# Weights and norm vectors laid out by partitions, branch B's bias added by VectorE

## The edit

The host lays the weights out so that each partition's data is contiguous in DRAM (`by_rows`), and gives the two norm vectors as 128x8. The loads of the projection weights become one transfer each; the queries' weights of branch B were eight. A unit is rounded with rows of 4 KB of bfloat16 written. Units 30 to 41 are cast during the first tile's gate and up matmuls, and no longer between the additions of the merge and in the output projection; the semaphores that release the units cover 6 units each. In branch B the identity matmuls go; VectorE adds a float32 table, kept for key head 0 and scaled by 1/16 for key head 1, to the scores in PSUM, one 128x512 addition for each key head, and ScalarE waits for it. `Order` gets both costs, so the order of the steps is computed anew.

```diff
@@ attention_items(): branch B
-                                  grp=grp, rows=16 if ty < 0 else 128, bias=False, nb=nbias, head_start=False,
+                                  grp=grp, rows=16 if ty < 0 else 128, bias=(ty >= 0), nb=nbias, head_start=False,
                                   tile_start=False))
                 n += 1
+                nbias += 1 if ty >= 0 else 0
@@ Order.emit
-            rd["s"] = self.run("pe", [("half", n - 1)], 0.84 if it.get("ty", -1) >= 0 else 0.41) + 0.15
+            rd["s"] = self.run("pe", [("half", n - 1)], 0.41) + 0.15
@@ build_nc
-    bwt = A.alloc("bwt", [128, 3, 2, 512], BF16)
+    bwt = A.alloc("bwt", [128, 3, 512], F32)
@@
     def scr_group(u):
-        return 0 if u < 8 else 1 if u < 18 else 2 if u < 30 else 3
-    SCR_ALL = (8, 10, 12, 12)
+        return u // 6
@@ program_tensor
-                    if blk >= 0:
-                        for g in range(2):
-                            pe.matmul(PS3[:, sbank(n, g), :], lhsT=ident[:, :], rhs=bwt[:, it["ty"], g, :],
-                                      start=True, stop=False, skip_group_check=True)
                     for g in range(2):
                         ins = pe.matmul(PS3[:rows, sbank(n, g), :].rearrange("p (r q) -> p r q", q=128),
                                         lhsT=KTb[g * 64:(g + 1) * 64, c0:c0 + rows],
-                                        rhs=QTb[T % 2][g * 64:(g + 1) * 64, :, q0:q0 + 128], start=(blk < 0), stop=True,
-                                        skip_group_check=True)
+                                        rhs=QTb[T % 2][g * 64:(g + 1) * 64, :, q0:q0 + 128], start=True, stop=True)
@@ program_vector
+                    else:
+                        ve.scalar_tensor_tensor(out=sb, in0=bwt[:, it["ty"], :], scalar=(1.0, 1.0 / 16.0)[s],
+                                                in1=sb, op0=ALU.mult, op1=ALU.add).then_inc(v_b, 1)
@@ program_gpsimd
-        po.dma_start(out=Wk[:], in_=w_in[:, 512:1024].rearrange("(c p) n -> p c n", p=128)).then_inc(d_wk, 16)
+        po.dma_start(out=Wk[:].rearrange("p c n -> p (c n)"), in_=w_k).then_inc(d_wk, 16)
...
-                for g in range(2):
-                    for r in range(4):
-                        po.dma_start(out=Wqb[:, :, r * 128 + g * 64:r * 128 + (g + 1) * 64],
-                                     in_=w_in[:, 1536 + (g * 4 + r) * 64:1536 + (g * 4 + r + 1) * 64].rearrange("(c p) d -> p c d", p=128)
-                                     ).then_inc(d_wqb, 16)
+                po.dma_start(out=Wqb[:].rearrange("p c n -> p (c n)"), in_=w_qb).then_inc(d_wqb, 16)
@@
         def cast_unit(u):
-            if u < 4:
-                wsrc = (w_ba, w_bb)[u % 2]
-                po.dma_start(out=w_scr[u].rearrange("p (c n) -> p c n", n=512),
-                             in_=wsrc[:, (u // 2) * 512:(u // 2 + 1) * 512].rearrange("(c p) n -> p c n", p=128)
-                             ).then_inc(d_scr[scr_group(u)], 16)
...
+            n = 1024 if u in (35, 41) else 2048
+            po.dma_start(out=w_scr[u][:, 0:n], in_=w_units[u][:, 0:n]).then_inc(d_scr[u // 6], 16)
@@
-            elif k == "W" and st[1] == 0 and st[3:] == (1, 1):
-                cast_unit(38 + st[2])
+            elif k == "gu" and st[1] == 0 and st[3:] == (0, 1) and st[2] < 12:
+                po.wait_ge(t_job, ring[st[:4]]["j"] + 1)
+                cast_unit(30 + st[2])
             elif k == "Y" and st[3] == 1:
                 T, f = st[1:3]
-                if T == 0:
-                    cast_unit(30 + f)
@@ program_sync
-        sp.dma_start(out=gmix[:], in_=n_mix.rearrange("(c p) -> p c", p=128), allow_slow_non_contiguous=True).then_inc(d_id, 16)
+        sp.dma_start(out=gmix[:], in_=n_mix).then_inc(d_id, 16)
...
-                sp.wait_ge(d_scr[scr_group(u)], 16 * SCR_ALL[scr_group(u)])
+                sp.wait_ge(d_scr[scr_group(u)], 16 * 6)
@@ new, on the host
+def by_rows(w):
+    return w.reshape(w.shape[0] // 128, 128, w.shape[1]).transpose(1, 0, 2).reshape(128, -1)
```

More of the change, by code:

```diff
@@ L58, in make_consts @@
     dist = np.abs(np.arange(896, dtype=np.float64)[None, :] - 384.0 - kl)
-    bw = np.zeros((128, 3, 2, 4, 128), np.float64)
+    bw = np.zeros((128, 3, 4, 128), np.float64)
     ql = np.arange(128, dtype=np.float64)[None, :]
-    for g in range(2):
-        for r in range(4):
[L63 to L69, removed]
+    for r in range(4):
+        s = 8.0 * SLOPE_B[r]
+        d0 = 128.0 + ql - kl
+        bw[:, 0, r, :] = np.where(d0 <= 128.0, -s * d0, NEG)
+        bw[:, 1, r, :] = -s * np.abs(ql - kl)
+        d2 = 128.0 + kl - ql
+        bw[:, 2, r, :] = np.where(d2 <= 128.0, -s * d2, NEG)
+    return (cst.astype(np.float32), dist.astype(np.float32), bw.reshape(128, 1536).astype(np.float32),
             np.eye(128).astype(ml_dtypes.bfloat16))
@@ L542, in build_nc @@
     meta = din("meta_tokens", [NMETA, D])
[L543 to L551, removed]
+    w_k, w_v, w_q, w_qb = [din(n, [128, 4096]) for n in ("w_k", "w_v", "w_q", "w_qb")]
+    w_kvb = din("w_kvb", [128, 2048])
+    w_units = din("w_units", [UNITS, 128, 2048])
+    w_gates = din("w_gates", [4, 128, 4096])
+    n_mix = din("norm_mix", [128, 8])
+    n_ffn = din("norm_ffn", [128, 8])
     n_fin = din("norm_final", [D])
@@ L557, in build_nc @@
     wt_d = din("wtab", [128, 896])
-    bwt_d = din("bwtab", [128, 3072], BF16)
+    bwt_d = din("bwtab", [128, 1536])
     ident_d = din("ident", [128, 128], BF16)
@@ L672, in build_nc @@
     t_first, a_first, v_first = sem("t_first"), sem("a_first"), sem("v_first")
-    d_kst, d_vst, d_qst, d_scr = sem("d_kst"), sem("d_vst"), [sem("d_qst0"), sem("d_qst1")], [sem(f"d_scr{i}") for i in range(4)]
+    d_kst, d_vst, d_qst, d_scr = sem("d_kst"), sem("d_vst"), [sem("d_qst0"), sem("d_qst1")], [sem(f"d_scr{i}") for i in range(7)]
     d_tab, d_q, d_kv = sem("d_tab"), [sem("d_q0"), sem("d_q1")], [sem("d_kv0"), sem("d_kv1")]
@@ L690, in build_nc @@
     GLAST = ring["G", 7, 7, 1]["j"]
-    first_b = min(it["grp"] for it in tiles[0] if it["br"] == "B")
+    tr_of = {}
     def block_rows(kb):
@@ L779, in program_tensor @@
                 elif kind == "QB":
-                    pe.wait_ge(d_wqb, 128)
+                    pe.wait_ge(d_wqb, 16)
             if jb["j"] >= 6:
@@ L843, in program_tensor @@
                     pe.wait_ge(v_first, count1["v"])
-                if it["br"] == "B" and it["grp"] == first_b:
-                    pe.wait_ge(d_tab, 32)
                 if it["tile_start"]:
@@ L1153, in program_vector @@
                     sb = PS3[:, sbank(it["n"], s), :]
-                    off = 384 - 128 * (it["blk"] - 4 * it["T"])
-                    ve.scalar_tensor_tensor(out=sb, in0=wtab[:, off:off + 512], scalar=-8.0 * SLOPE_A[it["h"]],
-                                            in1=sb, op0=ALU.mult, op1=ALU.add).then_inc(v_b, 1)
+                    if it["br"] == "A":
+                        off = 384 - 128 * (it["blk"] - 4 * it["T"])
+                        ve.scalar_tensor_tensor(out=sb, in0=wtab[:, off:off + 512], scalar=-8.0 * SLOPE_A[it["h"]],
+                                                in1=sb, op0=ALU.mult, op1=ALU.add).then_inc(v_b, 1)
+                    else:
+                        ve.scalar_tensor_tensor(out=sb, in0=bwt[:, it["ty"], :], scalar=(1.0, 1.0 / 16.0)[s],
+                                                in1=sb, op0=ALU.mult, op1=ALU.add).then_inc(v_b, 1)
             elif k == "v" and st[1]["last"] and st[1]["br"] == "A":
@@ L1296, in program_gpsimd @@
         po.memset(Vb[:, :, :, 64:65], 1.0).then_inc(p_ones, 1)
-        po.dma_start(out=Wk[:], in_=w_in[:, 512:1024].rearrange("(c p) n -> p c n", p=128)).then_inc(d_wk, 16)
+        po.dma_start(out=Wk[:].rearrange("p c n -> p (c n)"), in_=w_k).then_inc(d_wk, 16)
         def load_weights(k):
             if k == 0:
-                po.dma_start(out=Wkvb[:], in_=w_in[:, 2048:2304].rearrange("(c p) n -> p c n", p=128)).then_inc(d_wkvb, 16)
+                po.dma_start(out=Wkvb[:].rearrange("p c n -> p (c n)"), in_=w_kvb).then_inc(d_wkvb, 16)
@@ L1302, in load_weights @@
             elif k == 1:
-                po.dma_start(out=Wv[:], in_=w_in[:, 1024:1536].rearrange("(c p) n -> p c n", p=128)).then_inc(d_wv, 16)
+                po.dma_start(out=Wv[:].rearrange("p c n -> p (c n)"), in_=w_v).then_inc(d_wv, 16)
             elif k == 2:
-                po.dma_start(out=Wq[:], in_=w_in[:, 0:512].rearrange("(c p) n -> p c n", p=128)).then_inc(d_wq, 16)
+                po.dma_start(out=Wq[:].rearrange("p c n -> p (c n)"), in_=w_q).then_inc(d_wq, 16)
             else:
-                for g in range(2):
-                    for r in range(4):
-                        po.dma_start(out=Wqb[:, :, r * 128 + g * 64:r * 128 + (g + 1) * 64],
-                                     in_=w_in[:, 1536 + (g * 4 + r) * 64:1536 + (g * 4 + r + 1) * 64].rearrange("(c p) d -> p c d", p=128)
-                                     ).then_inc(d_wqb, 16)
```

(49 more changed lines are left out.)

## What the kernel has to compute

```python
h = rms_norm(x, norm_mix); proj = h @ w_in             # 1024 -> 4352: q, k, v of A and B, gates
# branch A: differential attention, 4 heads, all keys, bias -slope * |q - k|
attn = softmax(q1 k1 / 8 + bias) - lam * softmax(q2 k2 / 8 + bias);  y_a = rms_norm(attn @ v)
# branch B: 8 query heads on 2 key heads, keys within 128 and the meta tokens, a sink logit
bias = -slopes[g, r] * |q - k|;   s = where(|q - k| <= 128, q k / 8 + bias, -inf)
p = exp(s - m);                   y_b = (p / (sum(p) + exp(sink - m))) @ v
x = x + (sigmoid(ga) * (y_a @ w_ba) + sigmoid(gb) * (y_b @ w_bb)) @ w_out
h = rms_norm(x, norm_ffn)
x = x + (silu(h @ w_ff_gate) * (h @ w_ff_up)) @ w_ff_down
out = rms_norm(x, norm_final)                          # slopes of B: 2 ** -1 ... 2 ** -8
```

## The kernel as it stood

| | before |
|---|---|
| median of 3 runs | 2681.95 us |
| the profiled execution, its own time | 2692.48 us |
| its span in the profile (core 4; all cores 2654.5 to 2690.7) | 2690.7 us |
| PE busy | 2521.5 us (94%) |
| DVE busy | 1049.5 us (39%) |
| ACT busy | 1365.9 us (51%) |
| POOL busy | 440.7 us (16%) |
| chain that ended last, by engine | PE 82%, DMA 8%, DVE 3%, issue 2%, ACT 2%, POOL 1% |

### Its profile

The page is one execution under the profiler, slowest core; times in us unless marked ns, Lnnn a source line. Parts: engine busy times, 40 slices in busy tenths (PEclk is TensorE's granted clock), DMA queues, the critical chain, the costliest instruction groups (busy, mean ns, idle before and its releaser), DMA issues.

```text
span 2690.7 us, 50653 instructions; the slowest of 8 cores (2654.5 to 2690.7 us)
## 1 busy us (share of the span) xinstructions
PE 2521.5 (94%) x17296; PEld 1220.5 (45%) x17296; DVE 1049.5 (39%) x1899; ACT 1365.9 (51%) x2334; POOL 440.7 (16%) x596
## 2 busy tenths in 40 slices
PE   5999989899799999999999999999999999999898
PEld 2444434344344444444444444444444444444333
DVE  3333201012343454345444543453444354435532
ACT  2222246465366556656565666556655655655211
POOL 3011012012210221122112211221131122102200
PEclk9889989999899999999999999999999999999999
DMA  9966387955883363346234532543264336322542
GB/s 187 188 133 142 85 215 165 184 144 195 191 162 99 142 212 116 97 146 228 99 99 160 198 115 83 198 173 108 82 221 147 110 101 244 123 93 79 212 131 96
DMA packets 164290, 397.10 MB, mean 148 GB/s; under 512 B 23936, under 2 KB 72832, under 8 KB 159952
## 3 DMA queue, kind: packets, MB, share of 16 engines
q1 hardware_dynamic: 104304, 308.48, 35.3%
q0 software_dynamic: 59744, 85.39, 16.5%
HBM read 357.09 MB, written 88.64 MB: 166 GB/s over the span
## 4 chain that ended last, share of the span: by engine, by line
PE 82%; DMA 8%; DVE 3%; issue 2%; ACT 2%; POOL 1%; SPq 1%; DVEq 0%; ACTq 0%; POOLq 0%
PE psf L958 23%; PE psf L973 12%; PE psf L881 12%; PE psf L855 8%; PE psf L913 5%; DMA g_scr<-gst 5%; PE psf L937 4%; PE psf L925 4%; PE psf L816 2%; PE psf L789 2%; PE psf L801 2%; PE psf L813 2%; PE psf L862 2%; PE psf L865 1%; PE psf L887 1%
## 5 line engine op out<-in xcount | busy, mean ns | idle before, releaser
L1038 ACT ACTIVATE Pt<-psf,cst 128x512 bf16<-128x512 f32 x1160 | 733.8, 684 | 354.8 <-PE psf L855 351.8
L958 PE MATMUL psf<-mT,Wr 128*128 128x512 bf16 x2816 | 702.3, 381 | 8.2 <-DVE tg L1267 3.9
L1041 ACT ACTIVATE Pt<-psf 128x512 bf16<-128x512 f32 (+1 forms) x572 | 322.4, 591 | 362.3 <-DVE psf L1155 218.8
L881 PE MATMUL psf<-kvv,Pt 128*128 128x129 bf16 x5664 | 442.1, 222 | 22.8 <-DVE ybb L1198 7.3
L881 PEld LDWEIGHTS psf<-kvv,Pt 128*128 128x128 bf16 x5664 | 368.1, 98 | 187.7 <-issue 68.2
L958 PEld LDWEIGHTS psf<-mT,Wr 128*128 128x128 bf16 x2816 | 239.3, 98 | 300.0 <-issue 96.5
L973 PE MATMUL psf<-Wr,hidT 128*128 128x512 bf16 x1408 | 352.9, 380 | 0.5 <-issue 0.2
L855 PE MATMUL psf<-qt,kvk 64*128 64x512 bf16 x1416 | 277.1, 387 | 26.1 <-ACT Pt L1041 13.3
L913 PE MATMUL psf<-Zt,Wg 128*128 128x512 bf16 x1024 | 257.9, 388 | 21.6 <-ACT gst L1050 21.6
L1267 DVE SCALAR_TENSOR_TENSOR tg<-tg,psf 128x512 f32<-128x512 f32 x176 | 120.7, 686 | 308.0 <-ACT tg L1068 308.0
L1155 DVE SCALAR_TENSOR_TENSOR psf<-wtab,psf 128x512 f32<-128x512 f32 x256 | 165.0, 690 | 114.1 <-PE psf L855 113.7
(11 more groups left out here) (116 smaller groups left out, 2119.1 us busy)
## 6 DMA issues: line engine op xcount, KB each, us to landing
Wr<-w_scr SPq DMA_DIRECT2D x320, 512.0 KB, 4.2
g_scr<-gst SPq DMA_DIRECT2D x128, 256.0 KB, 5.0
sgG<-g_scr SPq DMA_DIRECT2D x64, 512.0 KB, 12.3
kvv<-v_scr POOLq DMA_DIRECT2D x16, 1032.0 KB, 8.3
xt<-x SPq DMA_DIRECT2D x32, 512.0 KB, 7.2
kvk<-k_scr POOLq DMA_DIRECT2D x16, 1024.0 KB, 5.3
h<-x SPq DMA_DIRECT2D x32, 512.0 KB, 5.6
out<-h SPq DMA_DIRECT2D x32, 512.0 KB, 3.2
```

The source lines that it names most:

```text
L881: ins = pe.matmul(PS3[:, ob, oo:oo + 129], lhsT=Pt[n % 2][:rows, s, qb * 128:(qb + 1) * 128], rhs=va, start=(it["first"] and ri % 3 == 0), ...
L958: ins = pe.matmul(bank(rbank(name)), lhsT=w[:, c * 256 + f % 2 * 128:c * 256 + (f % 2 + 1) * 128], rhs=mT[:, c, :], start=(c == 0), stop=( ...
L1038: act.activation(out=Pt[n % 2][:, half, :], in_=PS3[:, sbank(n, half), :], func=AF.Exp, scale=0.125, bias=cst[:, col:col + 1]).then_inc(a_ ...
L1041: act.activation(out=Pt[n % 2][:rows, half, :], in_=PS3[:rows, sbank(n, half), :], func=AF.Exp, scale=0.125).then_inc(a_p, 1)
```

## Timing with the edit

Slower: a run takes 1.3% more time than it did.

The changed kernel took 2711.89 us (median of four runs, 2705.36 to 2717.31) against 2680.39 us for the kernel before: a ratio of 1.013, 95% interval 1.0109 to 1.015. It is 31.5 us slower; 2623 us were forecast.

The account below looks back on a forecast made before the run. The prediction took the kernel to be bound by TensorE, busy 94% of the span. Its terms, 47 + 16 + 14 - 18 = 59 us, led from 2682 to 2623 us, with a range of 2598 to 2652 us.

Parts of the forecast that it names:

- The bias saves 47 us of TensorE and costs 18 us of new waits.: Branch B's scores: 188 identity matmuls gone save 47 us; VectorE's additions add 18 us of TensorE's waits.
- its 39% of the whole span: VectorE, given 188 additions of 0.69 us, 130 us, was 39% busy; little of that was expected on the path.
- The norm vector lands 10 us earlier and the start gains 16 us.: First loads: with whole rows per partition the vector lands some 10 us earlier; start with query weights gains 16 us.
- Moving the casts out of the merge gives back 14 us.: Merge of the gates: casts moved into the first tile's gate and up matmuls give back about 14 us of wait.
- The way to no gain that the forecast named: Branch B's additions hold up TensorE 0.35 us each, 65 us; start and merge give back 15 us: 2685 us.
- The chance of 0.4 for a time within 2% of the kernel before: Whole kernel: within 2% had chance 0.4, faster by over 2% 0.57, slower by over 2% 0.03.

## Review

### Why the prediction was wrong

The main cause of the slower time is a queue that the forecast never looked at. It put the new layouts down as gains only, and what they do to the transfers beside them at nothing. Laying the units of weights out contiguously made each cast of a unit 16 packets of 32 KB, and GpSimd issues up to ten such casts in a burst during the gate matmuls. The stores of the gates share the DMA engines. For some 40 us of the longest stall two of their 2 KB packets began for each 4.7 us packet of a cast (263 beside 128). Their four buffers stayed full, ScalarE stopped, and then TensorE: its idle time in the gate stage rose from 25.0 to 70.6 us. The stage grew from 351.5 to 397.2 us, more than the whole loss of 31.5 us. Two runs show it. With the rows of the scratch set 4224 bytes apart (4 KB packets) the stage fell to 375.5 us and the kernel from 1.013 to 1.0052 times the kernel before. With the casts issued one by one, at the pace of the gate matmuls and with the 32 KB packets kept, the stage took 337.5 us and the kernel 0.9893 times. The additions and the new order of the steps are no cause of their own: with the bias moved alone the stage took 352.2 us. With only the bias put back on TensorE it took 384.2 us, 13 us less than in the changed kernel, and why is open.

Point by point:

- "The bias saves 47 us of TensorE and costs 18 us of new waits." The saving was there, but nothing was left of it: with the bias moved alone, the kernel took 1.0008 times the time before (0.9995 to 1.0021). In tiles 1 to 7, 142 matmuls of 0.25 us are gone, 35.5 us. TensorE's idle time there rose from 77 to 89 us on the cores with all records, so the waits were sized about right. Its busy time fell by only 15 us of the 35.5, for its low clock rose from 25.2 to 66.5 us; at half speed, 41 us of it lose about 20 us, an estimate. With the bias put back on TensorE the low clock fell to 24.7 us. So 3 us are left. The step that failed is that no term stood for the clock. It goes back to judging VectorE by its 39% of the whole span. The 12 blocks of branch B of a tile stand together; in the third tile's, the one looked at, VectorE's busy time went from 14 to 30 us, and in the last 14 us it was busy 13.13.
- "The norm vector lands 10 us earlier and the start gains 16 us." It gained nothing: the first gate matmul began at 309.0 us, against 306.2. Over the cores the vector took 13.2 to 14.4 us after the change and 13.3 to 14.4 before it. Its many small pieces were not what it waited for. In the traces shown here it is issued at 2.92 us and lands at 17.0 and 17.3; the transfer of the key weights, issued at 1.68 us, took 15.1 us in both and lands at 16.8. On two other cores of the changed kernel it landed 1.6 and 1.8 us behind them. Another order of the first loads was not tried, so that the full DMA of the start is the cause is argued and not shown. The wait of 4.6 us for the query weights did go.
- "Moving the casts out of the merge gives back 14 us." It did: the wait for the merged gates fell by 12.9 us, and the stretch behind the gate stage from 273.7 to 252.8 us. Of these 21 us, the bias moved alone gave 5.
- The way to no gain that the forecast named, 2685 us with additions that cost TensorE 65 us, was not it: they cost about what they saved, 32 of 35.5 us in tiles 1 to 7, and the loss was elsewhere. The chance of 0.4 for a time within 2% of the kernel before came true by luck, since no path to it went through the stores. That the change could slow down transfers it doesn't touch was missing, among the terms and among the rivals.

### What to carry to other kernels

When a transfer is made more contiguous, ask how large its packets become, how many such transfers are queued at once, and which small, frequent stores share the DMA engines. Here fewer packets moved the same bytes and took the share of the DMA engines that the compute engines were waiting on. Background casts want a wait that paces them by the work beside them; one such line was worth 2.3% here (from 1.013 to 0.9893 times the kernel before), more than the 0.8% of the smaller packets. And when work moves from the bounding engine to one that looks idle, read that engine's load in the stretch where the work lands.

### What the runs showed of the hardware

- A DRAM-to-DRAM cast from float32 to bfloat16 with both sides contiguous left as packets of 32,768 bytes, each 4.7 us of one DMA engine in a burst of ten (3.6 us with the casts issued one by one); with the destination's rows 4224 bytes apart, as packets of 4,096 bytes of 0.59 us; with 512-byte pieces, 0.08 us.
- In a burst of ten casts the stores of 256 KB went out at 4 in 47 us beside 32 KB packets, 8 in 50 us beside 4 KB packets and 20 in 59 us beside 512-byte packets. Beside 32 KB packets issued one by one it was 20 in 50 us.
- A vector of 4 KB took 13.2 to 14.4 us as 128 rows of 32 bytes and 13.3 to 14.4 us as 1,024 pieces of 4 bytes, with a 1 MB transfer issued ahead of it in both.
- TensorE's granted clock fell to 0.50 behind a stretch in which it was busy 10.83 of 14 us in many short pieces: no single wait there was longer than 1.12 us.
